# Row maxima of attention: a diagonal tile, ones matmuls and ScalarE copies in place of a transpose and a VectorE product

**Trace summary.** How to read it: one execution, slowest core, us unless ns; L and a number is a source line. 1 busy time by engine, 2 the same in 40 slices (tenths; PEclk the granted TensorE clock), 3 DMA queues, 4 the chain that set the end, 5 groups by cost and what they waited for, 6 DMA issues and landing times.

```text
span 3568.3 us, 40367 instructions
## 1 busy us (share of the span) xinstructions
PE 3382.1 (95%) x15032; PEld 2693.2 (75%) x15032; DVE 2456.2 (69%) x4096; ACT 1620.7 (45%) x1962; POOL 656.5 (18%) x366
## 2 busy tenths in 40 slices
PE   7999999967889999979999999999999999999997
PEld 5788878755566666657777888888888888888886
DVE  5899999947777676446565665666656756576566
ACT  5669896125556665652222333333333333333332
POOL 1012132324555665730000000000000000000000
PEclk9999999978999999989999999999999999999999
DMA  6323333533212111044555432323322333233230
GB/s 169 52 83 97 116 102 101 184 93 73 53 52 57 38 45 35 10 136 150 183 165 143 139 122 94 107 87 117 123 92 95 122 118 103 89 111 107 93 106 33
DMA packets 232926, 356.35 MB, mean 100 GB/s; under 512 B 43421, under 2 KB 150573, under 8 KB 218782
## 3 DMA queue, kind: packets, MB, share of 16 engines
q1 hardware_dynamic: 231678, 349.42, 31.4%
q0 software_dynamic: 1056, 4.36, 0.3%
HBM read 289.60 MB, written 64.13 MB: 99 GB/s over the span
## 4 chain that ended last, share of the span: by engine, by line
PE 64%; DVE 7%; issue 3%; ACT 2%; DMA 1%; POOL 1%; SPq 0%; POOLq 0%; DVEq 0%; ACTq 0%
PE rs_ps L88 17%; PE rs_ps L89 17%; PE rs_ps L90 17%; PE rs_ps L1553 2%; PE rs_ps L1528 2%; PE rs_ps L1529 2%; PE rs_ps L1487 2%; PE rs_ps L1555 2%; PE rs_ps L1554 2%; DVE den L1378 1%; PE rs_ps L1531 1%; DMA m_pr<-in_w_pb_dram 1%; PE rs_ps L1534 1%; PE rs_ps L1533 1%; DVE m_junk L1193 1%
## 5 line engine op out<-in xcount | busy, mean ns | idle before, releaser
L90 PE MATMUL rs_ps<-m_xh,m_ul 128*128 128x512 f32 x1536 | 597.5, 389 | 0.0
L88 PE MATMUL rs_ps<-m_xh,m_uh 128*128 128x512 f32 x1536 | 597.5, 389 | 0.0
L89 PE MATMUL rs_ps<-m_xl,m_uh 128*128 128x512 f32 x1536 | 597.5, 389 | 0.0
L1103 ACT ACTIVATE m_c<-rs_ps,m_cb,m_cw 128x512 f32<-128x512 f32 x192 | 148.8, 777 | 748.6 <-PE rs_ps L90 748.6
L953 POOL TENSOR_TENSOR plo<-pf,phi 128x1024 fp32r<-128x1024 f32 x168 | 402.0, 2394 | 329.1 <-ACT phi L1012 325.8
L88 PE MATMUL frt_acc<-frt_xh,frt_wh 128*128 128x512 f32 x864 | 338.8, 392 | 10.1 <-issue 7.1
L89 PE MATMUL frt_acc<-frt_xl,frt_wh 128*128 128x512 f32 x864 | 338.2, 391 | 0.0
L90 PE MATMUL frt_acc<-frt_xh,frt_wl 128*128 128x512 f32 x864 | 337.8, 391 | 0.0
L90 PEld LDWEIGHTS rs_ps<-m_xh,m_ul 128*128 128x128 f32 x1536 | 288.3, 188 | 60.1
L89 PEld LDWEIGHTS rs_ps<-m_xl,m_uh 128*128 128x128 f32 x1536 | 288.3, 188 | 59.8
L88 PEld LDWEIGHTS rs_ps<-m_xh,m_uh 128*128 128x128 f32 x1536 | 288.3, 188 | 59.7
(11 more groups left out here) (265 smaller groups left out, 7349.9 us busy)
## 6 DMA issues: line engine op xcount, KB each, us to landing
m_ur<-in_w_up_dram SPq DMA_DIRECT2D x96, 1024.0 KB, 4.8
m_dr<-in_w_down_dram SPq DMA_DIRECT2D x64, 768.0 KB, 4.5
zt<-frt_out SPq DMA_DIRECT2D x108, 256.0 KB, 4.7
frt_wr<-in_w_main_dram SPq DMA_DIRECT2D x51, 512.0 KB, 4.4
m_raw<-zt SPq DMA_DIRECT2D x64, 256.0 KB, 4.0
m_sg<-zt SPq DMA_DIRECT2D x64, 256.0 KB, 4.6
frt_xr<-in_xt_dram SPq DMA_DIRECT2D x12, 1024.0 KB, 7.6
yt<-y SPq DMA_DIRECT2D x32, 256.0 KB, 2.3
```

What stands on the lines that cost most here:

```text
L88: pe.matmul(out, ahi, bhi, start=first, stop=False)
L89: pe.matmul(out, ahi, blo, start=False, stop=False)
L90: return pe.matmul(out, alo, bhi, start=False, stop=last)
L1103: act.activation(c[:, k % 2, a, :], up(k, a), ACT.Identity, scale=cw[:, 2, a, k % NS:k % NS + 1], bias=cb[:, a, k % NS:k % NS + 1]).then_i ...
```

**Old kernel.**

| what | value |
|---|---|
| median of 3 runs | 3570.11 us (3568.71 to 3571.76) |
| the profiled execution: its own time, its span | 3570.11 us, 3568.3 us |
| mean granted TensorE clock | 0.977 |
| PE busy over the span | 3382.1 us (95%) |
| DVE, ACT, POOL busy over the span | 2456.2, 1620.7, 656.5 us (69%, 45%, 18%) |
| attention, 770 to 1520 us: PE, DVE, ACT, POOL busy | 658.74, 522.63, 449.14, 427.39 us |

**Reference program.**

```python
def sparse_attention(q, k, v, qi, ki, wi, bias_a):
    ...
        logits = jnp.einsum('bqhd,bqkd->bhqk', qb, kg,
                            preferred_element_type=jnp.float32) * scale
        bias = bias_a[t5_bucket(q_pos[None, :, None] - sel)]
        logits = logits + jnp.transpose(bias, (0, 3, 1, 2)).astype(jnp.float32)
        logits = jnp.where(valid[:, None], logits, -jnp.inf)
        p = jax.nn.softmax(logits, axis=-1)
        return jnp.einsum('bhqk,bqkd->bqhd', p.astype(v.dtype), vg)
...
def sliding_window_attention(q, k, v, sinks, bias_b):
    ...
    m = jnp.maximum(jnp.max(logits, axis=-1, keepdims=True), sink)
    e = jnp.exp(logits - m)
    p = e / (jnp.sum(e, axis=-1, keepdims=True) + jnp.exp(sink - m))
    o = jnp.einsum('bnhgqk,bnkhd->bnqhgd', p.astype(v.dtype), vb)
```

**Change tried.** The small transpose of `mm8` and the VectorE product that wrote 8 rows of `q2` are gone. VectorE now builds `dg`, 128 x 1024: for each head the negative identity, scaled by that head's maxima. Two matmuls of 512 columns with a 128 x 128 tile of ones sum `dg` over the partitions, so that each row of `sq` holds the negative maxima, and ScalarE copies 64 such rows into `q2`, in two halves. `klo` and `klb` have ones in one row instead of eight. The plan has two spreads for each block, not before two ticks after the maximum, each counted as 0.5 of a tick's room instead of 0.2, and the scores of a block wait in the plan for the maximum of the block two before it, and no longer for its spread. `q2` takes only its lower 64 rows from the queries.

```diff
-                        + [("top", b, x) for x in tops_of(b)] + [("max", b, 0), ("spread", b, 0)])
+                        + [("top", b, x) for x in tops_of(b)] + [("max", b, 0), ("spread", b, 0), ("spread", b, 1)])
...
             if op == "spread":
-                return tick >= peaked[b] + 1
-            if op == "top" and b >= 2 and b - 2 not in spread_at:
+                return tick >= peaked[b] + 2
+            if op == "top" and b >= 2 and b - 2 not in peaked:
                 return False
...
                         spread_at[b] = tick
-                        left -= 0.2
+                        left -= 0.5
...
-            pool.memset(f32(klo[DH:DH + HEADS]), 1.0).then_inc(S["c2"], 1)
...
+            pool.memset(f32(klo[DH:DH + 1]), 1.0).then_inc(S["c2"], 1)
...
-                act.activation(q2[:, b % NQ, :], kr[:, b % 2, :], ACT.Copy, scale=SCALE).then_inc(S["qr"], 1)
+                act.activation(q2[0:DH, b % NQ, :], kr[0:DH, b % 2, :], ACT.Copy, scale=SCALE).then_inc(S["qr"], 1)
...
+                elif op == "spread":
+                    act.wait_ge(S["nm"], 2 * b + x + 1)
+                    act.activation(q2[DH:P, b % NQ, x * CH:(x + 1) * CH], sq[DH:P, where[(op, b, x)] % 2, :], ACT.Copy).then_inc(S["q2d"], 1)
...
-                    dve.tensor_tensor(mm8[:, b % 2], mm8[:, b % 2], snk[:], ALU.max).then_inc(S["mmd"], 1)
+                    link(dve.tensor_tensor(mm8[:, b % 2], mm8[:, b % 2], snk[:], ALU.max))
                 else:
-                    dve.tensor_reduce(mm8[:, b % 2], mx[:, b % 2, :, 0:-(-(n + 1) * P // CH)], AX.X, ALU.max).then_inc(S["mmd"], 1)
-
-            def spread(b):
-                dve.wait_ge(S["nm"], b + 1)
-                src = sq[0:HEADS, where[("spread", b, 0)] % 2, 0:P]
-                dve.tensor_tensor(q2[DH:DH + HEADS, b % NQ, :].rearrange("p (h q) -> p h q", h=HEADS),
-                                  src.rearrange("p (o q) -> p o q", o=1).broadcast_to([HEADS, HEADS, P]),
-                                  own[0:HEADS].rearrange("p (h q) -> p h q", h=HEADS), ALU.mult).then_inc(S["q2d"], 1)
+                    link(dve.tensor_reduce(mm8[:, b % 2], mx[:, b % 2, :, 0:-(-(n + 1) * P // CH)], AX.X, ALU.max))
+                if b:
+                    dve.wait_ge(S["nm"], 2 * b)
+                dve.tensor_tensor(dg[:].rearrange("p (h q) -> p h q", h=HEADS),
+                                  nid[:].rearrange("p (o q) -> p o q", o=1).broadcast_to([P, HEADS, P]),
+                                  mm8[:, b % 2].rearrange("p (h o) -> p h o", o=1).broadcast_to([P, HEADS, P]),
+                                  ALU.mult).then_inc(S["dgd"], 1)
+                dve.wait_ge(S["dgd"], b + 1)
...
                     elif op == "spread":
-                        pe.wait_ge(S["q2d"], b + 1)
+                        pe.wait_ge(S["q2d"], 2 * b + x + 1)
...
-                pe.wait_ge(S["q2d"], b + 1)
+                pe.wait_ge(S["q2d"], 2 * (b + 1))
...
                     r = bank((op, b, x))
-                    pe.wait_ge(S["mmd"], b + 1)
-                    pe.transpose(sq[0:HEADS, r, 0:P], mm8[:, b % 2, :], ident[:]).then_inc(S["nm"], 1)
+                    pe.wait_ge(S["dgd"], b + 1)
+                    pe.wait_ge(S["c2"], 12)
+                    pe.matmul(sq[:, r, :], ones[:], dg[:, x * CH:(x + 1) * CH], start=True, stop=True).then_inc(S["nm"], 1)
```

More of the change, by code:

```diff
@@ L594, with stage_rest @@
 ORDER = "0 w 1 w 2 w 3 w 4 w 5 w 6 w 7 w 8 w 9 w 10 w 11 w 12 w 13 14 w 15 w w"
-def stage_rest(nc, zt, mask, sinks, yt, ident, near, nearq, kva, pf, plo, phi, own, y, den, M,
+def stage_rest(nc, zt, mask, sinks, yt, ident, near, nearq, kva, pf, plo, phi, dg, y, den, M,
                x_in, w_pa, w_pb, w_o, ln1_g, ln1_b, x1, w_up, conv_w, conv_b, w_down, ln2_g, ln2_b, out):
@@ L611, in stage_rest @@
         bhi, blo, bq, msk, cm, cms = (M[n] for n in ("bhi", "blo", "bq", "msk", "cm", "cms"))
-        idb, idr, irep, junk, mx, mm8, snk = (M[n] for n in ("idb", "idr", "irep", "junk", "mx", "mm8", "snk"))
+        idb, idr, nid, irep, ones, junk, mx, mm8, snk = (M[n] for n in ("idb", "idr", "nid", "irep", "ones", "junk", "mx", "mm8", "snk"))
         ps = s.ps("ps", [P, 8, CH])
@@ L619, in stage_rest @@
                  "lq0", "lq1", "lm0", "lm1", "lm2", "lb0", "lb1", "qr", "qd", "kh", "kd", "vt", "vh", "vd", "sqd", "sqr", "dvl",
-                 "mmd", "nm", "q2d", "std", "ex", "ph", "pl", "pv", "eva", "evd", "rc", "yd", "st0", "st1")
+                 "dgd", "nm", "q2d", "std", "ex", "ph", "pl", "pv", "eva", "evd", "rc", "yd", "st0", "st1")
         S = {n: s.sem(f"a_{n}") for n in names}
@@ L934, in _ @@
             pool.memset(f32(vlb[:, 5, :, 0:DH]), 0.0).then_inc(S["c2"], 1)
+            pool.memset(f32(ones[:]), 1.0).then_inc(S["c2"], 1)
             pool.memset(cms[:], NEG).then_inc(S["c2"], 1)
@@ L940, in _ @@
                                base=P, channel_multiplier=1).then_inc(S["c2"], 1)
-            pool.wait_ge(S["c2"], 8)
+            pool.wait_ge(S["c2"], 9)
             pool.memset(cms[:, 0:1], 0.0).then_inc(S["c2"], 1)
-            pool.wait_ge(S["c2"], 9)
-            pool.memset(f32(klo[DH:DH + HEADS]), 1.0).then_inc(S["c2"], 1)
             pool.wait_ge(S["c2"], 10)
-            pool.memset(f32(klb[DH:DH + HEADS]), 1.0).then_inc(S["c2"], 1)
+            pool.memset(f32(klo[DH:DH + 1]), 1.0).then_inc(S["c2"], 1)
             pool.wait_ge(S["c2"], 11)
+            pool.memset(f32(klb[DH:DH + 1]), 1.0).then_inc(S["c2"], 1)
+            pool.wait_ge(S["c2"], 12)
             for op, b, x in plan:
@@ L1159, in _ @@
             dve.tensor_copy(idr[:], ident[:]).then_inc(S["cst"], 1)
-            dve.tensor_scalar(own[0:HEADS].rearrange("p (h q) -> p h q", h=HEADS),
-                              ident[0:HEADS, 0:HEADS].rearrange("p (h o) -> p h o", o=1).broadcast_to([HEADS, HEADS, P]),
-                              -1.0, None, ALU.mult).then_inc(S["cst"], 1)
+            dve.tensor_scalar(nid[:], ident[:], -1.0, None, ALU.mult).then_inc(S["cst"], 1)
             dve.tensor_copy(irep[:].rearrange("p (a b) -> p a b", a=4),
@@ L1171, in _ @@
             dve.wait_ge(S["cst"], 4)
-            dve.wait_ge(S["c2"], 11)
+            dve.wait_ge(S["c2"], 12)
             def top(b, x):
@@ L1365, in _ @@
                     negmax(b)
-                elif op == "spread":
-                    spread(b)
                 elif op == "finish":
@@ L1521, in logits @@
                     pe.wait_ge(S["kdone"], 1)
-                    pe.wait_ge(S["c2"], 11)
-                pe.wait_ge(S["q2d"], b + 1)
+                    pe.wait_ge(S["c2"], 12)
+                pe.wait_ge(S["q2d"], 2 * (b + 1))
                 for g in range(2):
@@ L1754, in build @@
                 ("bq", 147.5, [P, 2, HEADS, 2 * P], BF16), ("cm", 155.5, [P, 2 * P], BF16), ("cms", 156, [P, P], BF16),
-                ("idb", 156.25, [P, P], BF16), ("idr", 156.5, [P, P], F32R), ("irep", 157.5, [P, CH], BF16),
-                ("junk", 159, [P, 2, CH], BF16), ("mx", 161, [P, 2, HEADS, NCH], F32),
+                ("idb", 156.25, [P, P], BF16), ("idr", 156.5, [P, P], F32R), ("nid", 157, [P, P], F32), ("irep", 157.5, [P, CH], BF16),
+                ("ones", 158.5, [P, P], F32R), ("junk", 159, [P, 2, CH], BF16), ("mx", 161, [P, 2, HEADS, NCH], F32),
                 ("mm8", 161.25, [P, 2, HEADS], F32), ("snk", 161.5, [P, HEADS], F32),
@@ L1781, in build @@
         pf, = alias(("pf", [P, 4, QW], F32))
-        plo, phi, own = alias(("plo", [P, 4, QW], F32R), ("phi", [P, 4, QW], F32R), ("own", [P, QW], F32))
+        plo, phi, dg = alias(("plo", [P, 4, QW], F32R), ("phi", [P, 4, QW], F32R), ("dg", [P, QW], F32R))
         with nc.sbuf_tensor("area", [P, area], F32):
@@ L1788, in build @@
                 stage_front(nc, xt, w_idx, w_main, rel_bias, onehot, zt, mask, bands, ident, sca, khh, near, nearq, kva)
-                stage_rest(nc, zt, mask, attn_sinks[0], yt, ident, near, nearq, kva, pf, plo, phi, own, y, den, M,
+                stage_rest(nc, zt, mask, attn_sinks[0], yt, ident, near, nearq, kva, pf, plo, phi, dg, y, den, M,
                            x[0], w_pa[0], w_pb[0], w_o[0], ln1_g, ln1_b, x1, w_up[0], conv_w[0], conv_b[0], w_down[0], ln2_g, ln2_b, out[0])
```

**Outcome.** The edit cost 0.93% of the run time.

The changed kernel took 3602.76 us (median of 4 runs, 3597.21 to 3611.78) against 3569.41 us (median of 4) of the kernel before: ratio 1.0093, 95% interval 1.0077 to 1.0108, so 0.93% or about 33 us slower. Over all 22 runs of the changed kernel the median is 3602.72 us (3593.17 to 3611.78). The profiled execution took 3595.32 us, 25 us over the profiled one of before and near the low end of the changed kernel's runs, so the trace shows a little less than the whole difference.

The account below looks back on a forecast made before the run. PE, working 658.7 of 750 us in attention, was taken as the bound, so its added work is mostly paid. From 3570.1 us, 11.5 - 10 + 13 gave about +15 us: 3585 us, range 3571 to 3602.

Parts of the forecast that it names:

- VectorE's freedom: In attention, the diagonal tile no longer waits for PE's transpose (22.9 us of waits before): a credit of up to 10 us.
- PE's work: In attention, 64 added matmuls of 512 columns (14.7 us) less 32 removed transposes (3.2 us): net +11.5 us.
- The stops at ScalarE's copies: PE waits for a bank behind ScalarE's queue, about 1 us in perhaps half of 32 blocks: 10 to 16 us.
- The diagonal product: VectorE's diagonal tile in attention is as wide as the old spread of the maxima, so takes the same 1.2 us.
- The rival: In attention, earlier score maxima, hidden ScalarE copies and matmuls absorbed by PE's stops: about 3561 us; faster had chance 0.10.

**Why the prediction was wrong.**

The way was right, slower, and the size was not: +15 us was forecast and +33 us measured, and the median lies 0.8 us above the range. The main cause of the slowdown is the new handoff of the maxima: VectorE builds a diagonal tile, PE sums it into two banks, and ScalarE copies each bank in its program order before PE may use it again. A kernel with the changed order and two extra 512-column matmuls per block, but with the old transpose and VectorE product, took 3569.39 us (ratio 1.0008); the changed kernel stands at 1.0093, so the handoff makes about 30 us. The whole account: the order -13 us, the matmuls in that order +16 us, the handoff +30 us. The prediction had the order at nothing, the matmuls at +11.5 us, and the handoff at +13 us for the stops and -10 us for VectorE's freedom, so +3 us. The step that failed is this +3 us, where 30 us were measured: it counted only PE's stops at ScalarE's copies, too few of them, and set against them a credit that did not come.

**PE's work: +11.5 us.** This step said that 64 matmuls at 0.23 us, less 32 small transposes, are paid because PE works 658.7 of 750 us. That holds only in the changed order. Two extra matmuls per block cost 3 us in the old order and 16 us in the new one. The time windows over attention, with the columns PE, PEld, DVE, ACT and POOL busy (instructions), granted clock, DMA share, GB/s, are these, in turn for the kernel before, that with the extra matmuls, that with the changed order alone, that with the changed order and the extra matmuls, and the changed kernel:

```profile
769.10:1562.00 792.90, 698.71 (x3238) 487.78 (x3237) 533.93 (x1125) 480.57 (x597) 458.95 (x213) 0.94 0.19 49
...
771.50:1563.80 792.30, 703.79 (x3303) 492.65 (x3301) 532.94 (x1125) 481.47 (x597) 460.30 (x213) 0.96 0.19 49
...
769.80:1552.10 782.30, 690.53 (x3238) 484.44 (x3236) 527.44 (x1125) 480.93 (x597) 459.52 (x213) 0.95 0.19 50
...
766.40:1556.90 790.50, 704.38 (x3302) 497.31 (x3300) 527.93 (x1125) 481.62 (x597) 459.41 (x213) 0.95 0.19 49
...
770.00:1589.40 819.40, 710.42 (x3270) 494.80 (x3268) 539.24 (x1125) 517.21 (x661) 473.58 (x214) 0.96 0.18 47
```

The extra matmuls took 5.7 us out of PE's idle time in either order (94.2 to 88.5 us, and 91.8 to 86.1 us), so the stops hid as much in both. PE's busy time rose by 5.1 us in the old order, where the granted clock went from 0.94 to 0.96, and by 13.9 us in the new one, where it stayed at 0.95. All runs say the same of the clock: the median over the whole program rose from 0.979 (15 runs) to 0.981 (11 runs) with the matmuls in the old order, and was 0.979 with them (11 runs) and without (5 runs) in the new one. So, as far as one profiled execution of each kernel and the clocks of all runs show, the difference goes with the clock and not with the stops; why the clock rose in the one order is not shown.

**The order: not in the sum.** The plan holds the spread back two ticks after the maximum instead of one, and with the other rules of the plan this gave 13 us: the order alone took 3559.88 us, ratio 0.9964. PE's wait before the small transpose fell from 16.2 to 1.3 us, but other waits grew by about as much, so by what the order gains stays open.

**VectorE's freedom: -10 us.** This step credited part of the 22.9 us that VectorE waited for the transpose. No credit shows. VectorE's idle time only moved: these are its groups for the product and the score maxima (count, busy us, mean ns, idle before), first of the kernel with the changed order and the extra matmuls,

```profile
L1194 DVE CUSTOM_DVE_ANT_0 m_junk<-rs_ps,m_msk 128x512 bf16<-128x512 f32 (+3 forms) x304 | 181.1, 616 | 75.4 <-PE rs_ps L1488 37.8 <-PE rs_ps L1491 36.3
...
L1208 DVE TENSOR_TENSOR m_q<-rs_ps,own 8x1024 fp32r<-8x1024 f32 x32 | 38.9, 1216 | 54.8 <-PE rs_ps L1575 54.5
```

then of the changed one, whose product waits 1.1 us:

```profile
L1195 DVE CUSTOM_DVE_ANT_0 m_junk<-rs_ps,m_msk 128x512 bf16<-128x512 f32 (+3 forms) x304 | 181.0, 616 | 114.6 <-PE rs_ps L1490 58.6 <-PE rs_ps L1487 54.1
```

VectorE now waits for PE's scores instead of PE's transpose. And PE's wait for the score maxima, which stand behind the longer product in VectorE's order, grew from 24.6 us in that kernel to 30.2 us; with the product cut to 128 of 1024 columns it was 24.2 us.

**The stops at ScalarE's copies: +13 us.** The mechanism was the forecast one, a bank that waits behind the exponential and the rounding, and the size of a stop was right (1 us forecast, 25.2 us in 23 stops measured), but there were 23 of them and not 16, and a copy took 0.59 us where half of 1.03 was assumed. In the stop that starts at 1073.95 us, PE had 1.6 us of its own work from the end of the ones matmul on and ScalarE gave the bank back after 2.5 us, where about 1.9 and 2.9 us were assumed without a row for them. What the sum left out is what else the handoff does. In the pair of profiled executions attention took 28.9 us longer than with the old handoff in the same order (819.4 against 790.5 us), of which PE was idle for 22.9 us and busy for 6.0 us. The idle part can be read from PE's waits, 700 to 1600 us. Those of the kernel with the old handoff are

```profile
PE rs_ps L1488 <- DVE m_mx L1194: 24.6, 25, 7.1
...
PE rs_ps L1488 <- DVE m_mm L1183: 13.8, 8, 2.5
...
PE rs_ps L1488 <- DVE m_q L1208: 7.2, 5, 2.9
...
PE rs_ps L1481 <- DVE m_q L1208: 3.7, 2, 2.6
...
PE rs_ps L1529 <- DVE m_q L1208: 1.3, 1, 1.3
PE rs_ps L1573 <- DVE m_mm L1203: 1.3, 1, 1.3
```

The new stops of 25.2 us at ScalarE's copies take the place of 12.2 us at VectorE's product (+13.0 us); the wait for the score maxima grew from 24.6 to 30.2 us (+5.6 us); and the wait before the matmul that brings the maxima over, now for the diagonal tile, from 1.3 to 6.1 us (+4.8 us). This makes 23.4 us. The wait for a window's maxima is the same in both (13.8 and 13.9 us). All this is a reading of one execution each. Five runs that relieve one link each show from the other side that no single link is the whole:

| changed kernel, but with | against the changed kernel |
|---|---|
| ScalarE's copies ahead of its exponential | -13 us |
| the copies on VectorE | -9 us |
| copies of 8 columns instead of 512 | -9 us |
| a diagonal product of 128 columns instead of 1024 | -10 us |
| one matmul, copy and bank turn per block instead of two | -17 us, of which 7 are the matmuls |

These overlap and don't add up; each ratio is uncertain by about 5 us, a difference of two by about 7 us. ScalarE's place in the chain agrees with the Trainium skill, page "PSUM — Partial Sum Buffer", section "Engine vs sequencer instructions", which calls the queues of ScalarE, VectorE and GpSimd strictly first in, first out: the trace has the copy starting at 1074.28 us, 1.95 us after its matmul had ended, as soon as the rounding before it was done.

**The clock does not explain the slowdown.** A stop of PE can be paid again after it ends. After one stop of 2.5 us the time windows of the changed kernel read:

```profile
1060.00:1063.00 3.00, 0.53 (x2) 0.19 (x1) 2.94 (x5) 1.35 (x2) 1.55 (x1) 1.00 0.00 0
1063.00:1070.00 7.00, 6.39 (x20) 3.95 (x19) 5.90 (x12) 2.09 (x2) 3.31 (x3) 0.56 0.01 2
1070.00:1080.00 10.00, 8.52 (x36) 5.12 (x34) 5.35 (x14) 6.78 (x10) 3.81 (x3) 0.96 0.09 26
```

The clock of 0.56 means that PE ran mostly at 1.2 GHz instead of 2.4 GHz in those 7 us, and PE's timeline shows it in the starts, 0.43 us apart where 0.23 is usual:

```profile
1067.25 0.63 PE L1555 MATMUL rs_ps<-phi,m_vlb 128*128 128x512 f32 x1
1067.67 0.63 PE L1487 MATMUL rs_ps<-m_khh,m_qst 128*128 128x512 f32 x1
```

But this stop is a wait for a window's maxima, and the kernel with the changed order alone has it too, with such a fall behind it:

```profile
1048.00:1051.00 3.00, 0.54 (x5) 0.23 (x4) 2.92 (x6) 1.67 (x2) 1.22 (x1) 0.98 0.00 0
1051.00:1055.00 4.00, 4.00 (x12) 2.42 (x13) 4.00 (x8) 0.42 (x1) 1.12 (x1) 0.58 0.02 4
```

Over all of attention the changed kernel's granted clock was 0.96, against 0.95 with the old handoff in the same order, and the median of the runs over the whole program is 0.979 for both (22 and 11 runs). So no lower clock stands behind the 30 us. What makes the 6.0 us of longer busy time was not isolated.

**The diagonal product: 1.2 us.** Its least time is that (1.22 us), but its mean is 1.49 us and its longest 3.17 us, against a steady 1.22 us of the product before.

**The rival, 3561 us,** assumed that VectorE's freedom brings the score maxima earlier, that the copies hide in ScalarE's idle time, and that PE's present stops absorb the matmuls. The matmuls did cost only 3 us in the old order, and a kernel in the new order gained 13 us; but the maxima came no earlier and the copies did not hide, so the rival was far off.

**What to carry to other kernels.**

Price an operation moved to another engine by when its result comes, not by its length: look at what stands ahead of it in that engine's order, and at which buffer the next engine needs meanwhile. Judge the operations and the order of a change apart; here the order gained 13 us and the operations cost 46 us, and the gain was to be had alone. A full PE does not say whether more PE work is paid: the same 64 matmuls cost 3 us in one order and 16 us in another. And before a stop or a slower clock is put down to a change, look for it in the kernel that lacks only that part.

**What the runs showed of the hardware.**

VectorE's product of two SBUF tiles and GpSimd's subtraction, which reads SBUF too, hold each other up. This is the timeline of the changed kernel:

```profile
1314.14 2.38 POOL L954 TENSOR_TENSOR plo<-pf,phi 128x1024 fp32r<-128x1024 f32 x1 [1.40 <-ACT phi L1013]
1314.21 0.19 DVE L1204 TENSOR_REDUCE m_mm<-m_mx 128x8 f32<-128x32 f32 x1
1314.43 3.17 DVE L1207 TENSOR_TENSOR dg<-m_nid,m_mm 128x1024 fp32r<-128x1024 f32 x1
```

GpSimd ends at 1316.52 us, and the product ends at 1317.60 us, 1.08 us later, a little less than its own 1.22 us: it had waited for most of that time. In sum the two groups got 8.8 us (38.9 to 47.7 us) and 15 us (402.0 to 417.4 us) longer, and with a product of 128 columns GpSimd's was back at 403.2 us. The product before, which read PSUM, ran from 1108.30 us for 1.22 us beside this subtraction, and neither was longer than usual:

```profile
1108.35 2.36 POOL L953 TENSOR_TENSOR plo<-pf,phi 128x1024 fp32r<-128x1024 f32 x1 [3.00 <-DVE den L1378]
```

The Trainium skill, page "SBUF — State Buffer", section "Who interferes with whom", says that a VectorE instruction with two SBUF inputs contends with a GpSimd instruction that reads SBUF, while one with at most one SBUF input, outside the two-port modes, does not; the trace agrees on both, as the old product, which took one input from PSUM, was 1.215 to 1.217 us long in all 32 blocks.
